# Sample units first in the retention stage, its routing over three prompt units, router products in two passes

## The chip, the cores and the metric

The kernel runs on one core of a Trainium2 chip. The metric is the device time of one execution in microseconds, the median over runs. TensorE (PE) multiplies matrices, VectorE (DVE) and ScalarE (ACT) work on elements, GpSimd (POOL) does small work and issues DMAs by its own queue, SyncE (SP) issues the loads of weights. All of them run their own queue of instructions and wait for one another by semaphores.

## What is computed

A trunk of two layers for two groups of rows with shared weights: a prompt of 256 rows and a sample of 512, each 1024 wide, in float32. Layer 0 mixes by retention, layer 1 by neighbourhood attention; behind each mixer stand a mixture of 16 experts, in which every expert chooses its rows, and a gated embedding.

```python
for i in range(DEPTH):
    hn = rms_norm(h, mix_norm[i])
    h = h + (retention_mixer(hn, ...) if i % 2 == 0 else neighbourhood_attention(hn, ...))
    h = h + expert_choice_moe(rms_norm(h, ffn_norm[i]), router_w[i], ...)
    h = h + per_layer_embedding(h, p[i], ...)
return rms_norm(h, final_norm)

def expert_choice_moe(h, router_w, w_gate, w_up, w_down):
    cap = EC_CAPACITY * n_tok // N_EXPERTS       # 32 of 256 prompt rows, 64 of 512 sample rows
    aff = softmax(xt @ router_w)
    gates, idx = top_k(aff.T, cap)               # per expert
    xe = xt[idx]                                 # gather
    ...                                          # SwiGLU, scaled by gates, added at idx
```

Retention has 4 heads (keys of 256, values of 512). For each head and each group it forms q and k (turned by rotary), v and a gate g from the normed rows, scores with a decay that depends on the head, outputs, a group norm, the gate, and a product with the output weights that is added to the residual.

## The kernel before

The stages follow one another: retention (0 to 682 us), routing and experts of layer 0 (to 1282), embedding, attention and its out-projection (to 1789), routing and experts of layer 1 (to 2394), embedding and final norm.

**Retention** runs over eight units, (head, group), listed in `UNITS` (line 33): group 0 is the prompt (2 tiles of 128 rows), group 1 the sample (4 tiles, `resid` 2 to 5). The order before is P0 S0 P1 S1 P2 S2 S3 P3, so prompt units stand between sample units, and the last one, `LAST`, is a prompt unit. A unit takes its weights in chunks of 1 MB (512 rows by 512 columns): `v0 v1 g0 g1`, then `qk0 qk1` of the *next* unit, then `o0 o1`. Each chunk goes through a relay: SP loads it into `raw` (L700), ScalarE rounds it to the high part (`split_ret`, L606), VectorE subtracts for the low part (`low_ret`, L615), and TensorE takes three products per tile and 128-column block, high by high, high by low and low by high (L1444). `raw` and `d_parts` are double: SP loads chunk c when VectorE has done chunk c-2, and ScalarE rounds chunk c when TensorE has finished chunk c-2.

Between chunks, in the order of the code, VectorE has the unit's other work: `decayed` (scores by the decay strip), `centred`, `gated`, `transposed`, `rotary(u+1)` behind the remainder of `o0`, and `added` (output products into `resid`, L1898). Where the next unit has another head than the one before (`new_head`), `strip(u+1)` (L1834 to L1836) stands behind the remainder of `o1` and `strip_exp` on ScalarE ahead of the rounding of `v0`; it is 128 x 896, for all rows of a head. With the order before this happens at units 0, 2, 4 and 6, three times between a sample and a prompt unit; between units 6 and 7 the head is the same.

**Routing** of a group: squares of the rows (ScalarE, L1017), `root` (GpSimd: rstd), `scaled` (VectorE, L1793: rows times rstd times gain, into `xn_mid` or `xn_late`), transposes on TensorE (`norm_columns`), the high part by ScalarE (`norm_high`, L1024), the low part by VectorE (`norm_low`, L1803), router products (`logits`, 24: eight blocks in three passes), copy, transposes back (`logit_tiles`), shift, exponential, sum and division (`normalised`), transposes (`affinities`), `by_expert`, and then rounds of `eight_best`, which each find eight of an expert's rows and strike them out (eight rounds for the sample, four for the prompt). The indices go by TensorE into `idx_t`; GpSimd gathers rows by them from `rows_normed` in memory (L907). Ahead of that `stored_group` has stored `rows_summed` (the residual) and `rows_normed` (`scaled`'s rows) through GpSimd's queue, one DMA per normed tile, and the gather waits until they have landed (`rows_stored`). The sample's routing of layer 0 lies in the last unit: its squares, transposes and products stand among that unit's chunks, its rounds run on from there past the unit's end. The prompt's routing of layer 0 starts when that unit ends. In layer 1 the order of out-projection and routing is given by `OUT_ORDER`: `out20` is the product of tile 2, half 0, `norm2` the transposes of tile 2.

At the start SP issues, in order, the first rows, `qk0` and `qk1`, the tables, `v0`, then `x_sample` (L733), then `v1`.

## Time and profile before

| | us |
|---|---|
| median of 3 runs (lowest, highest) | 2486.73 (2486.14, 2489.03) |
| the profiled execution | 2483.04 |
| its span, first to last instruction | 2481.3 |
| PE busy in the span | 2391.4 (96%) |
| DVE busy | 1717.5 (69%) |
| ACT busy | 1342.2 (54%) |
| POOL busy | 296.3 (12%) |
| 642 to 682.4 (last retention unit): PE busy, DVE busy | 39.10, 32.11 of 40.40 |
| 682.4 to 717.5 (routing 0): PE busy, mean granted clock | 21.04 of 35.10, 0.85 |
| 1789 to 1829 (routing 1): PE busy, mean granted clock | 20.50 of 40.00, 0.71 |

The profile is of one execution, and its times add up to its own time, not to the median. A timeline row has the start and the length of one instruction or of a run of like ones (`x24`), the engine, the line of the kernel, the tile written and those read, and in brackets how long the engine had stood idle and what it waited for. A wait for several things is put down to the one that came last. A row of `SPq` or a POOL row with DMA is an issue: its landing is in the table of DMA issues, as a median over those in the window.

### The profile page before, as it was taken

To read this page: it belongs to the slowest core of one execution; us is meant where nothing else is said; L and a number is where in the kernel's file an instruction comes from. 1 tells how busy PE (TensorE), PEld (TensorE's weight loads), DVE (VectorE), ACT (ScalarE), POOL (GpSimd) and SP (SyncE) were. 2 spreads that over 40 slices of the span, in tenths; PEclk is the share of its full clock that TensorE was granted. 3 is DMA by queue.
4 is the path that set the end of the run, shared out by engine and by line. 5 is a ranking of instruction groups with operands and counts; after the bars stand their busy time and mean duration, and the time that the engine had idled before them with its cause. 6 is when DMAs were issued, how large, how long until landed. Compare 5 with 4: busy or idle time off the path is not lost.

```text
span 2481.3 us, 33679 instructions
## 1 busy us (share of the span) xinstructions
PE 2391.4 (96%) x11982; PEld 1967.2 (79%) x11982; DVE 1717.5 (69%) x1845; ACT 1342.2 (54%) x1454; POOL 296.3 (12%) x360
## 2 busy tenths in 40 slices
PE   8999999999979999999999999998879999999997
PEld 6878788677768888888878888887668888888876
DVE  6455455345779888888866556555478888888864
ACT  4223223122457777777764444444247777777762
POOL 1000000000111111111111101000111111111011
PEclk9999999999989999999999999998989999999999
DMA  6424324222499999999970523232399999999941
GB/s 236 127 71 137 112 89 141 68 92 86 170 360 399 389 389 390 396 391 394 359 184 22 138 84 93 90 89 77 120 343 394 395 390 390 389 396 394 345 135 43
DMA packets 210962, 577.28 MB, mean 233 GB/s; under 512 B 24385, under 2 KB 65857, under 8 KB 210753
## 3 DMA queue, kind: packets, MB, share of 16 engines
q1 hardware_dynamic: 193584, 526.35, 56.7%
q0 software_dynamic: 17296, 49.83, 7.9%
q8 instruction: 54, 0.88, 0.2%
q14 instruction: 28, 0.22, 0.0%
HBM read 547.80 MB, written 30.43 MB: 233 GB/s over the span
## 4 chain that ended last, share of the span: by engine, by line
PE 91%; DVE 3%; DMA 3%; ACT 1%; issue 1%; POOL 0%; SPq 0%; DVEq 0%; POOLq 0%; ACTq 0%
PE bank L1558 42%; PE bank L1444 37%; PE bank L1373 5%; PE bank L1381 4%; PE bank L1746 2%; PE bank L1726 1%; DMA rows_normed<-xn_late 1%; DVE d_parts L615 1%; DMA m_x<-rows_normed,idx_t 0%; DMA resid<-in_x_sample 0%; DMA rows_summed<-m_y,idx_out 0%; DMA raw<-in_ret_w_in 0%; DVE top_i L1946 0%; DVE m_at L1948 0%; DMA resid<-rows_summed 0%
## 5 line engine op out<-in xcount | busy, mean ns | idle before, releaser
L2080 DVE TENSOR_TENSOR w_parts<-wt,w_parts 128x2048 fp32r<-128x2048 f32 x384 | 874.5, 2289 | 134.7 <-ACT w_parts L1135 125.8
L1135 ACT CAST w_parts<-wt 128x2048 fp32r<-128x2048 f32 x384 | 734.3, 1913 | 195.9 <-PE bank L1558 185.4
L1558 PE MATMUL bank<-w_parts,m_xt 128*128 128x512 f32 x2976 | 689.3, 390 | 2.1 <-ACT m_y L1193 2.1
L1558 PEld LDWEIGHTS bank<-w_parts,m_xt 128*128 128x128 f32 x2976 | 556.1, 188 | 117.5 <-issue 2.9
L1444 PE MATMUL bank<-d_parts,xt 128*128 128x512 f32 (+1 forms) x1872 | 388.7, 364 | 5.0 <-DVE d_parts L615 5.0
L1558 PE MATMUL bank<-w_parts,m_hidt 128*128 128x512 f32 x1632 | 383.4, 394 | 2.8 <-DVE m_hidt L2072 2.8
L1444 PEld LDWEIGHTS bank<-d_parts,xt 128*128 128x128 f32 x1872 | 316.4, 190 | 62.2 <-issue 7.0
L1558 PEld LDWEIGHTS bank<-w_parts,m_hidt 128*128 128x128 f32 x1632 | 306.4, 189 | 66.5 <-issue 3.3
L615 DVE TENSOR_TENSOR d_parts<-raw,d_parts 128x512 fp32r<-128x512 f32 (+1 forms) x168 | 216.9, 1299 | 166.6 <-ACT d_parts L606 166.1
L606 ACT CAST d_parts<-raw 128x512 fp32r<-128x512 f32 (+1 forms) x168 | 183.8, 1105 | 245.8 <-PE bank L1444 237.2
L1444 PE MATMUL bank<-xt,d_parts 128*128 128x256 f32 (+1 forms) x1536 | 284.7, 341 | 8.4 <-DVE d_parts L615 3.1
L1444 PEld LDWEIGHTS bank<-xt,d_parts 128*128 128x128 f32 x1536 | 235.5, 190 | 39.6 <-issue 9.3
L1444 PE MATMUL bank<-e_w,xt 128*128 128x512 f32 x576 | 133.6, 391 | 0.0
L1444 PE MATMUL bank<-d_parts,r_ot 128*128 128x512 f32 x576 | 132.2, 390 | 0.0
L1444 PEld LDWEIGHTS bank<-d_parts,r_ot 128*128 128x128 f32 x576 | 107.6, 188 | 22.9 <-DVE r_ot L1891 0.3
L1444 PEld LDWEIGHTS bank<-e_w,xt 128*128 128x128 f32 x576 | 107.3, 188 | 21.9
L1325 ACT ACTIVATE n_p<-n_s,nmx 128x256 f32<-128x256 f32 (+1 forms) x96 | 52.4, 546 | 82.7 <-DVE nmx L2252 70.1
L907 POOL DMA_INDIRECT m_x<-rows_normed,idx_in x26 | 86.5, 3326 | 21.9 <-POOL idx_in L904 19.5
L904 POOL COPY idx_in<-idx_t 96x1 uint32 x26 | 19.6, 755 | 531.5 <-PE bank L1373 531.5
L860 POOL TENSOR_SCALAR meansq<-mv 128x1 f32<-128x1 f32 x24 | 4.6, 190 | 552.0 <-DVE mv L1871 552.0
L1381 PE MATMUL bank<-r_v,r_s 128*128 128x512 f32 x160 | 70.2, 593 | 0.0
L1106 ACT ACTIVATE r_tmp<-bank 128x512 f32<-128x512 f32 x24 | 14.4, 599 | 102.9 <-PE bank L1444 102.9
(186 smaller groups left out, 2064.6 us busy)
## 6 DMA issues: line engine op xcount, KB each, us to landing
wt<-in_exp_w_gate SPq DMA_DIRECT2D x128, 1024.0 KB, 12.9
wt<-in_exp_w_up SPq DMA_DIRECT2D x128, 1024.0 KB, 12.8
wt<-in_exp_w_down SPq DMA_DIRECT2D x128, 1024.0 KB, 12.4
raw<-in_ret_w_in SPq DMA_DIRECT2D x32, 1024.0 KB, 5.1
raw<-in_na_w_in SPq DMA_DIRECT2D x24, 1024.0 KB, 5.4
raw<-in_ret_w_in SPq DMA_DIRECT2D x32, 512.0 KB, 4.6
raw<-in_ret_w_out SPq DMA_DIRECT2D x16, 1024.0 KB, 5.2
raw<-in_ple_w_gate SPq DMA_DIRECT2D x8, 1024.0 KB, 8.5
```

Source lines behind the costliest of these rows:

```text
L606: nc.scalar.copy((d_parts[:, b, 0, :] if dst is None else dst)[:, cols], raw[:, b, cols]).then_inc(part_h, 1)
L615: nc.vector.tensor_tensor(low[:, cols], raw[:, b, cols], high[:, cols].bitcast(F32), ALU.subtract)\
L907: nc.gpsimd.indirect_dma_start(out=m_x[:, :], out_offset=None, in_=rows_normed[l], in_offset=bass.IndirectOffsetOnAxis(ap=rows, axis=0)).t ...
L1135: nc.scalar.copy(w_parts[c % RING][:, 0, :], wt[:, place // 2, place % 2 * 2048:place % 2 * 2048 + 2048])\
L1325: nc.scalar.activation(n_p[:, u % 2, 0:w], n_s[:, u % 2, 0:w], ACT.Exp, bias=nmx[:, u % 2:u % 2 + 1], scale=-1.0, accum_out=den[:, t % 2, ...
L1373: last = nc.tensor.transpose(b[:, c * w:(c + 1) * w], src, ident[0:k, 0:k])
L1381: last = nc.tensor.matmul(b[0:m, 0:n], x, y, start=(c == 0), stop=(c == len(lhs) - 1))
L1444: ins = nc.tensor.matmul(b[0:m, 0:rhs.shape[-1]], lhs, rhs, start=(first and j == 0 and wk == xk == 0), stop=(last and j == tiles - 1 and ...
L1558: last = nc.tensor.matmul(b[:, :], lhs[x][:, 2 * k + j, :], w[:, part, j, f * HALF:(f + 1) * HALF], start=(k == j == 0 and x == part == 0) ...
L1726: last = nc.tensor.matmul(b[:, 0:nk * P], n_qk[qk][rows, h // 2, t * P:(t + 1) * P], n_qk[kk][rows, 2 + h // 2, k0 * P:(k0 + nk) * P], sta ...
L1746: last = nc.tensor.matmul(o_bank[:, h * NA_DH:(h + 1) * NA_DH], n_pt[:, v % 2, k * P:(k + 1) * P], n_v[:, k0 + k, h * NA_DH:(h + 1) * NA_D ...
L2080: v.tensor_tensor(w_parts[c % RING][:, 1, :], wt[:, k // 2, k % 2 * 2048:k % 2 * 2048 + 2048], w_parts[c % RING][:, 0, :].bitcast(F32), AL ...
```

## The change

It has five parts.

1. The units' order becomes P0 S0 S1 S2 S3 P3 P2 P1. Unit 5, `ROUTED`, is the first after the sample's last. Strips are now made for units 0, 2, 3, 4, 6 and 7, counted by `strips(u)`; the last two stand between prompt units.
2. The sample's routing of layer 0 moves into units 5 to 7: squares, transposes and products in unit 5, exponential, affinities and rounds 0 to 3 of the top-8 in unit 6, rounds 4 to 7 in unit 7.
3. Norms 1 and 4 transpose `resid` itself; the gain is multiplied into the router's weights once (`rw_gain`, a new load at c == 8 and one multiply in unit 1), and rstd is the scale of the exponential (one instruction per tile). `scaled` is then only needed for the stores. `xn_mid` has four buffers for six tiles: tiles 4 and 5 take those of 2 and 3 and wait on VectorE until the stores of these have landed (`sample_first`).
4. `rw_parts` holds the high and low part of the weights side by side, 32 columns, so that two passes of eight products (high and low rows) give all, and `logit_tiles` adds the halves by a product with `two`.
5. The load of `x_sample` is issued at c == 4, behind `v1`'s chunk, instead of c == 3. Squares of norms 1 and 4 stand behind the roundings, `keep_busy` of 20 products ahead of the prompt's transposes is gone, and `OUT_ORDER` and the order on VectorE in layer 1 follow.

```diff
-UNITS = [(0, 0), (0, 1), (1, 0), (1, 1), (2, 0), (2, 1), (3, 1), (3, 0)]
+UNITS = [(0, 0), (0, 1), (1, 1), (2, 1), (3, 1), (3, 0), (2, 0), (1, 0)]
+ROUTED = 5
...
-OUT_ORDER = ["out20", "out30", "out21", "out31", "out40", "norm2", "out41", "norm3", "out50", "norm4", "out51", "out00",
-             "norm5", "out10", "lg1", "out01", "lt1", "aff1", "out11", "norm0", "norm1"]
+OUT_ORDER = ["out20", "out30", "out21", "out31", "out40", "norm2", "out41", "norm3", "out50", "out51", "norm4", "norm5",
+             "out00", "lg1", "lt1", "out10", "aff1", "out01", "out11", "norm0", "norm1"]
...
-                if c == 3:
+                if c == 4:
                     sp.dma_start(resid[:, 2:TT, :], x_sample[0].rearrange("(t p) d -> p t d", p=P)).then_inc(x_in[1], 16)
...
+                    stored = sample_first[t - 2] if l == 0 and t in (2, 3) else done
-                    pool.dma_start(by_tile(rows_normed[l])[t - a], normed(m, t)).then_inc(done, 16)
+                    pool.dma_start(by_tile(rows_normed[l])[t - a], normed(m, t)).then_inc(stored, 16)
...
-                nc.scalar.activation(x, x, ACT.Exp).then_inc(moe_exp[l], 1)
+                act.wait_ge(norm_rs[n], nth(n, GROUP_TILES[g][-1]))
+                for t in GROUP_TILES[g]:
+                    nc.scalar.activation(m_lg[l][:, t, :], m_lg[l][:, t, :], ACT.Exp, scale=rstd[:, t:t + 1])\
+                        .then_inc(moe_exp[l], 1)
...
             for t in range(2):
+                norm_high(1, t)
+            for t in range(2):
                 squares(1, t)
-            for t in range(2):
-                norm_high(1, t)
...
+                for j in range(DT):
+                    for k in range(2):
+                        last = nc.tensor.matmul(b[0:2 * EXPERTS, 0:n], rw_parts[:, l, j, :], xt[k][:, j, first:first + n],
+                                                start=(j == k == 0), stop=(j == DT - 1 and k == 1))
...
-            keep_busy("route0", ("n1", 0, 0), 20)
             norm_columns(1, (0, 1))
...
+                if n == 1 and t >= 2:
+                    dve.wait_ge(norm_rs[n], 4)
+                    if t >= 4:
+                        dve.wait_ge(sample_first[t - 4], 16)
...
+                if u == ROUTED + 1:
+                    normalised(0, 1)
+                    for t in (4, 5):
+                        scaled(1, t)
                 low_ret("g0", u)
```

SP's queue at the start of the program: `raw` is a weight chunk (the 512-wide ones are v0, v1, g0, g1), `resid<-in_x_sample` the load of the sample's rows. Before:

```order
L729 DMA cos_t<-in_rope_cos 128x512
L730 DMA sin_t<-in_rope_sin 128x512
L731 DMA r_diff<-in_row_minus_col 128x896
L700 DMA raw<-in_ret_w_in 128x4x512
L733 DMA resid<-in_x_sample 128x4x1024
L700 DMA raw<-in_ret_w_in 128x4x512 x3
L700 DMA raw<-in_ret_w_in 128x4x256 x4
L735 DMA mask<-in_col_mask 128x1408
```

After:

```order
L757 DMA cos_t<-in_rope_cos 128x512
L758 DMA sin_t<-in_rope_sin 128x512
L759 DMA r_diff<-in_row_minus_col 128x896
L728 DMA raw<-in_ret_w_in 128x4x512 x2
L761 DMA resid<-in_x_sample 128x4x1024
L728 DMA raw<-in_ret_w_in 128x4x512 x2
L728 DMA raw<-in_ret_w_in 128x4x256 x4
L763 DMA mask<-in_col_mask 128x1408
```

The load of the sample's rows has moved behind one more chunk, v1.

VectorE between the last two units, from the end of rotary (`r_qk`): `d_parts` rows are the remainders of o1, v0, v1 and so on, `resid` rows are `added`, `xn_mid` rows are `scaled`. Before (unit 6, sample, into unit 7, prompt, same head):

```order
L1852 TENSOR_TENSOR r_qk<-r_tmp 128x256
L615 TENSOR_TENSOR d_parts<-raw,d_parts 128x2048
L1898 TENSOR_TENSOR resid<-resid,bank 128x512 x4
L615 TENSOR_TENSOR d_parts<-raw,d_parts 128x2048
L1898 TENSOR_TENSOR resid<-resid,bank 128x512 x4
L1793 SCALAR_TENSOR_TENSOR xn_mid_68<-resid,rstd,gain 128x1024
L615 TENSOR_TENSOR d_parts<-raw,d_parts 128x2048
L1793 SCALAR_TENSOR_TENSOR xn_mid_69<-resid,rstd,gain 128x1024
L615 TENSOR_TENSOR d_parts<-raw,d_parts 128x2048
```

After (unit 6, prompt, into unit 7, prompt, another head); `top_v`, `top_i` and `m_at` are one round of the top-8, `r_strip` ends the strip:

```order
L1907 TENSOR_TENSOR r_qk<-r_tmp 128x256
L2000 MAX top_v<-m_at_105 16x8
L2001 MAX_INDEX top_i<-top_v,m_at_105 16x8
L2003 MATCH_REPLACE m_at_105<-top_v,m_at_105 16x512
L628 TENSOR_TENSOR d_parts<-raw,d_parts 128x2048
L1889 TENSOR_SCALAR r_tmp<-r_diff,lg 128x896
L1890 TENSOR_SCALAR r_tmp<-r_diff,lg 128x896
L1891 TENSOR_TENSOR r_strip<-r_tmp 128x896
L1953 TENSOR_TENSOR resid<-resid,bank 128x512 x2
L628 TENSOR_TENSOR d_parts<-raw,d_parts 128x2048
L1953 TENSOR_TENSOR resid<-resid,bank 128x512 x2
L2000 MAX top_v<-m_at_105 16x8
```

A round now stands ahead of the remainder of o1, a strip behind it, and another round ahead of v1's; the scalings have gone from here.

ScalarE at the end of the last unit and in the routing of layer 0: first the rounding of o1, `xn_mid,sumsq` are squares, `xt` the roundings of the transposed rows, `m_at` the copy of the router's products, `m_lg` the exponential. Before:

```order
L606 CAST d_parts<-raw 128x2048
L1017 ACTIVATE xn_mid_66,sumsq<-resid 128x1024
L1017 ACTIVATE xn_mid_67,sumsq<-resid 128x1024
L1024 CAST xt_52<-bank 128x4x128 x4
L1049 COPY m_at_106<-bank 16x256
L1055 ACT_TABLE_LOAD
L1055 ACTIVATE m_lg_110<-m_lg_110 128x32
```

After:

```order
L619 CAST d_parts<-raw 128x2048
L1060 CAST xt_52<-bank 128x4x128 x4
L1053 ACTIVATE xn_mid_66,sumsq<-resid 128x1024
L1053 ACTIVATE xn_mid_67,sumsq<-resid 128x1024
L1085 COPY m_at_104<-bank 32x256
L1093 ACT_TABLE_LOAD
L1093 ACTIVATE m_lg_108<-m_lg_108,rstd 128x16 x2
```

The squares, on which rstd, `scaled` and the stores wait, have moved behind the roundings.

## Rows read from the trace of the kernel before

**Rows 1.** page, part 4: the chain that ended last, by engine
```profile
PE 91%; DVE 3%; DMA 3%; ACT 1%; issue 1%; POOL 0%; SPq 0%; DVEq 0%; POOLq 0%; ACTq 0%
```

**Rows 2.** timeline 12 to 45, all engines: start us, us, engine, line, op, tiles [idle before <-releaser]
```profile
16.09 0.51 SPq L733 DMA_DIRECT2D resid<-in_x_sample  x1
...
20.25 25.19 SPq L700 DMA_DIRECT2D raw<-in_ret_w_in  x5
...
37.61 2.29 DVE L615 TENSOR_TENSOR d_parts<-raw,d_parts 128x2048 fp32r<-128x2048 f32 x1
...
39.96 5.32 PE L1444 MATMUL bank<-d_parts,xt 128*128 128x512 f32 x13 [4.46 <-DVE d_parts L615]
```

**Rows 3.** DMA issues, 12 to 32: queue, op, count, KB each, median us to landing
```profile
raw<-in_ret_w_in SPq DMA_DIRECT2D x3, 1024.0 KB, 5.1
resid<-in_x_sample SPq DMA_DIRECT2D x1, 2048.0 KB, 11.2
```

**Rows 4.** timeline 600 to 642, TensorE, VectorE and ScalarE, unit 6 into 7
```profile
604.09 6.00 PE L1444 MATMUL bank<-xt,d_parts 128*128 128x256 f32 x48
...
609.01 0.42 DVE L1845 TENSOR_TENSOR r_tmp<-bank,cos_t 128x256 f32<-128x256 f32 x1
...
609.92 21.95 PE L1444 MATMUL bank<-d_parts,r_ot 128*128 128x512 f32 x96
610.12 1.91 ACT L606 CAST d_parts<-raw 128x2048 fp32r<-128x2048 f32 x1 [3.36 <-PE bank L1444]
...
614.00 2.29 DVE L615 TENSOR_TENSOR d_parts<-raw,d_parts 128x2048 fp32r<-128x2048 f32 x1
```

**Rows 5.** timeline 183 to 192, VectorE and ScalarE, a new head's strip
```profile
185.18 0.68 DVE L1834 TENSOR_SCALAR r_tmp<-r_diff,lg 128x896 f32<-128x896 f32 x1
...
187.74 0.95 ACT L1044 ACTIVATE r_strip<-r_strip 128x896 f32<-128x896 f32 x1 [5.43 <-DVE r_strip L1836]
```

**Rows 6.** timeline 668 to 690, VectorE and TensorE, end of the last unit
```profile
670.64 0.66 PE L1373 MATMUL bank<-ident,r_og 128*128 128x128 f32 x4 [1.30 <-DVE r_og L1883]
671.10 0.67 DVE L1945 MAX8 top_v<-m_at 16x8 f32<-16x512 f32 x1
...
673.37 0.69 DVE L1891 TENSOR_TENSOR r_ot<-bank,r_ot 128x512 fp32r<-128x512 f32 x1
```

**Rows 7.** DMA issues, 630 to 720, the rows_normed of layer 0
```profile
rows_normed<-xn_mid POOLq DMA_DIRECT2D x6, 512.0 KB, 11.1
```

**Rows 8.** timeline 682 to 709, ScalarE, VectorE, GpSimd and TensorE, routing 0
```profile
682.64 1.06 ACT L1017 ACTIVATE xn_mid<-resid 128x1024 f32<-128x1024 f32 x1 [8.92 <-DVE resid L1898]
...
685.48 2.48 DVE L1793 SCALAR_TENSOR_TENSOR xn_mid<-resid,rstd,gain 128x1024 f32<-128x1024 f32 x2
685.69 0.77 POOL L890 DMA_DIRECT2D rows_summed<-resid  x1
...
687.52 2.27 ACT L1024 CAST xt<-bank 128x512 fp32r<-128x512 f32 x4 [2.68 <-PE bank L1373]
...
688.26 0.53 POOL L894 DMA_DIRECT2D rows_normed<-xn_mid  x1 [0.63 <-DVE xn_mid L1793]
...
692.89 4.50 PE L1444 MATMUL bank<-xt,rw_parts 128*16 128x256 f32 x24 [3.78 <-DVE xt L1803]
...
707.14 0.16 DVE L1962 CAST idx_t<-bank 96x16 uint32<-96x16 f32 x1
...
708.34 2.99 POOL L907 DMA_INDIRECT m_x<-rows_normed,idx_t  x1 [19.55 <-issue]
```

**Rows 9.** DMA issues, 688 to 689, the prompt's last normed tile
```profile
rows_normed<-xn_mid POOLq DMA_DIRECT2D x1, 512.0 KB, 14.0
```

**Rows 10.** timeline 1766 to 1820, TensorE and GpSimd, layer 1
```profile
1769.70 5.67 PE L1444 MATMUL bank<-xt,rw_parts 128*16 128x512 f32 x24
...
1782.81 0.60 PE L1425 MATMUL bank<-ident,m_lg 128*16 128x128 f32 x4 [1.65 <-DVE m_lg L1924]
...
1819.32 2.98 POOL L907 DMA_INDIRECT m_x<-rows_normed,idx_t  x1 [24.00 <-DMA rows_normed<-xn_late]
```

More of the change, by code:

```diff
@@ L148, in norm_keys, with strips @@
     return [(f"n{n}", t, c) for t in tiles for c in range(2)]
+def strips(u):
+    return sum(new_head(k) for k in range(u + 1))
 def ret_keys():
@@ L358, in build @@
         mask = sb("mask", [P, MASK_W], BF16)
-        rw_parts = [sb(f"rw_parts{k}", [P, 2, DT, EXPERTS], F32R) for k in range(2)]
+        rw_parts = sb("rw_parts", [P, 2, DT, 2 * EXPERTS], F32R)
+        rw_gain = sb("rw_gain", [P, 2, DT])
+        two = sb("two", [2 * EXPERTS, EXPERTS])
         sumsq = sb("sumsq", [P, 8])
@@ L655, in norm_phase, with added_up @@
             return "naout" if n == 4 else "route0" if n == 1 and t < 2 else "ret"
+        def added_up(eng, n, t):
+            for f in range(2):
+                if n == 1:
+                    drained(eng, "ret", ("out", LAST, t, f) if t < 2 else ("out", ROUTED - 1, t - 2, f))
+                else:
+                    drained(eng, "naout", ("out", t, f))
         def norm_key(n, t, c):
```

248 lines of the change are left out of this document (142 added, 106 removed).

## The prediction

> **What bounds the kernel now.** I read the chain of work that ended last first: TensorE carries 91% of it [rows 1], so a wait of ScalarE, VectorE or a queue counts only where TensorE then stands still. Next come the places where TensorE does stand still and the change has an edit: the second weight chunk of the program, where it idles 4.46 us behind VectorE [rows 2]; the last retention unit [rows 6]; and the two routings, where it waits first for the index chain and the gather of layer 0 [rows 8], and for a store in layer 1 [rows 10]. Between these, in retention, the reader is to see a relay for each 1 MB chunk of weights: ScalarE rounds it (1.91), VectorE takes the remainder (2.29), TensorE multiplies. A sample unit multiplies for 21.95/2 = 11.0 us per output chunk [rows 4]; a prompt unit has half the rows, hence 5.5 us. So behind a sample unit the relay has 11 us for each chunk, behind a prompt unit 5.5. The change puts three prompt units in a row, and puts the strip of a new head and the sample's top-8 into them.
>
> The sum is made against the profiled execution, 2483.04 us; the median of the runs shown is 2486.73, 3.7 above it, which is added at the end.
>
> **1. Start: x_sample behind v1's chunk.** Now x_sample (2 MB) is issued at 16.09 and lands 11.2 us later, at 27.3; v1's chunk is issued at 20.25 [rows 2, 3]. TensorE starts v1 at 39.96, which is 12.7 after that landing: squares, rstd, two scalings, rotary, and only then the remainder of v1 at 37.61, all in VectorE's order, which the change leaves. After the change x_sample is issued behind v1's chunk, at about 20.25+0.4, and queues behind its 1 MB. A 1 MB chunk takes 5.1 from issue [rows 3], so v1's lands at about 25.5; x_sample's 2 MB, which needed 11.2 with 1 MB of v1 beside the second half, need an estimated 5.5 to 6 behind it: 31.0 to 31.6, 4.0 later. TensorE is busy nearly without a gap from there to the last unit, so nothing takes it up: **+4.0** (2.5 if the chunk overlaps more, 4.6 if v1 issues late).
>
> **2. Router products, two passes for three.** The sample's 24 products took 5.67 us in layer 1, in the same shape [rows 10]; 16 take 3.8: **-1.85** in unit 5 (layer 1 is in step 6). The extra multiply, the wider copy and the four exponents are small and lie on VectorE and ScalarE beside TensorE's work; the new router-gain load is a few KB. At nothing; without cover some 0.5.
>
> **3. From unit 5 to 6 (prompt to prompt, new head).** Count from the end of qk1, as at 604.09+6.00 = 610.1 [rows 4]: there VectorE's rotary ends 3.9 later and the remainder of o1 6.2 later (614.00+2.29). Unit 5 has the 3.8 us of logits before o0, and ScalarE copies the logits before it rounds o1, so o1 is ready at about +8.6 and o0 covers it (3.8+5.5 = 9.3). Then the strip: 187.74-185.18 = 2.56, its exponential 0.95 [rows 5], rounding of v0 1.91, remainder 2.29: ready at 8.6+7.7 = 16.3, while o1 ends at 9.3+0.5 (logit transposes)+5.5 = 15.3 at the latest, 14.7 at the earliest: 1.0 to 1.6. In the kernel before the same chain lay under 11-us chunks of a sample unit. v1 of unit 6 waits 0.65 more, since two scalings (2.48 for two [rows 8]) stand ahead of its remainder. Ahead of g0's remainder VectorE now waits for a thing it never waited for: scaled tiles 4 and 5 reuse the buffers of 2 and 3, so the stores of those must have landed. The six normed tiles of layer 0 land 11.1 us after issue in the median [rows 7], with stores of the residual ahead of them; alone, a store can't be much quicker than a 1 MB chunk's 5.1. At 6.5 the wait is covered to within 0.1, at 10 it costs 3. I take 0.8. Sum **+3.0** (2.3 to 5.1).
>
> **4. Units 6 and 7: five of the eight top-8 rounds in the relay.** One round is 673.37-671.10 = 2.27 us [rows 6]. They stand where remainders are due. In unit 6: round 1 stands ahead of centring and gating; the transposes of the gated rows wait for it, 2.27 less 0.4 of slack: 1.85. Round 2 stands between rotary and the remainder of o1: ready 6.2+2.3 = 8.5 after qk1, o0 ends at 5.5 (no logits here): 3.1. The strip of the third head follows: 7.7 against o1's 5.5, 2.3. Round 3 ahead of v1's remainder: 0.35. In unit 7, rounds 5 and 6 stand around gating and transposes, where the kernel before had rounds too and TensorE waited 1.30 [rows 6]: 1.4 more. Sum 1.85+3.1+2.3+0.35+1.4 = **+9.0** (5 if engines run further ahead than I count, 11 if not).
>
> Standing still has a second price: after the idle time at the start, 13 products of 512 columns took 5.32 us, 0.41 each [rows 2], against 21.95/96 = 0.23 [rows 4]: that is the lower clock, 1.2 for 2.4 GHz. Waits of 2 to 3 us lie at that border: **+1** (0 to 4).
>
> **5. Routing 0.** What follows the last unit's end, T0 = 682.4 (0.2 before the first squares, 682.64 [rows 8]): sixteen products for 24 on half the columns, no transposes behind scaling, and only the prompt's own rounds after; the transposes no longer wait for rstd and scaling. My count of VectorE's queue brings the index tile from T0+24.9 (707.14+0.16) to about T0+16.7: -8.2. But the gather also needs the stores of the normed rows, and these move the other way. Squares stood first, at 682.64, and now stand behind the four roundings that ended at 687.52+2.27 = T0+7.4 and, freed of scaling, will end at about T0+3.1: the 1 MB store, issued at T0+3.3, goes at T0+6.15, 2.9 later. The last normed tile, issued at T0+5.9 (688.26), stands behind the shifted logits: about T0+12. It landed 14.0 us after its issue [rows 9], at T0+19.9, because it queued behind the 1 MB; both together need from the first issue 19.9-3.3 = 16.6. So T0+6.15+16.6 = T0+22.7 is the earliest, and the gather goes at about T0+23.6, against T0+25.9 (708.34): **-2.3**. Bounds: -8.2 if landing does not bind; +1.4 if the last tile again needs 14.0 from its own issue.
>
> A page bears on this. The Trainium skill, "DMA: Bandwidth & Descriptors", section "Anatomy of one DMA — SWDGE (gpsimd) path", fits such a transfer with 2.0 us plus its bytes at 436 GB/s: my estimate from it is 3.2 us for a 0.5 MB tile. By that rule the stores would never bind. The trace does not agree: 11.1 and 14.0 us [rows 7, 9], with the weight loads of the experts in flight. The same page, "Queues, rings and completion order", has each DMA engine take packets in turn from the queues that have work, which fits a store that gets its half only while weights stream.
>
> **6. Layer 1.** Out-projection ends some 2.4 earlier: 1.85 of products again, 1.65 where TensorE waited for the sample's affinities [rows 10], less 1.1 for the copy and transposes that now follow at once. Routing 1 however already ends in a store: GpSimd stood 24.00 us for rows_normed [rows 10] before the gather. Its first store moves behind the roundings as in step 5, by some 3 us, its last by 6, and a sample tile's store falls into the same burst: landing +1.3 to +3.3 after the end of the stage. Net **-0.5** (-2 to +2).
>
> **Sum:** +4.0 -1.85 +3.0 +9.0 +1 -2.3 -0.5 = +12.35; 2483.04+12.35+3.7 = **2499**.
>
> **Rivals.** (a) *Not slower: the stores land early.* If 0.5 MB landed in about 5 us, as a lone load does [rows 3], the index chain alone would bind: -8.2 in routing 0, no wait in step 3 (-0.7), and in routing 1 the gather would follow the index tile, about 7 us before the present landing, -9.2 with the 2.4. Sum: 4.0-1.85+2.3+9.0+1-8.2-9.2 = -3; 2484, within 0.2%. It decides where landing falls under 5 us. For it: issued later, they find part of the experts' weights landed. Against: the landings of 14.0 and 24 us [rows 9, 10] show these loads fill the DMA engines past T0+20 in both routings. The fit of the Trainium skill named in step 5 would give this rival. (b) *The waits of steps 3 and 4 don't form*, because the relay runs a chunk ahead: only the top-8 around gating and half the strips cost, 4 in all with no clock loss. For it: in unit 7 of before TensorE stood still 1.30 at one place only, although rounds and scalings stand there too [rows 6]. Sum: 4.0-1.85+4-2.3-0.5 = +3.4; 2490. Against it: each chunk's buffer is freed only when TensorE has finished the chunk two before, so the rounding can't start early: that of o1 starts at 610.12, as qk1 ends [rows 4]. (c) *Larger:* each of three waits over 2 us is followed by products at 0.41, some 1.5 us each, and raw chunks are late because the sample's 4 MB of stores now fall into prompt units, whose relay has about 1 us to spare: +4 and +4 on the forecast, 2507. (d) *The routing isn't shortened at all:* +1.4 in step 5; 2503, inside the forecast's range.
>
> **How the numbers follow.** Forecast with (d) 0.57 (2493 to 2504); (a) 0.11; (b) 0.13; (c) 0.19. A measurement of this kernel tells 0.2%, 5 us, from no change: 2481.8 to 2491.7. Faster than that needs (a) and most of (b) together: 0.09. Same: the rest of (a) and most of (b): 0.15. Slower: 0.76. The range leaves out the lower half of (a) and the upper tail of (c): 2487 to 2508.
>
> **What would show it.** TensorE starts v1 near 44; its first products in units 6 and 7 (o1, v0, v1) show idle time ended by VectorE's remainders, 2 to 3 us each; the retention stage ends some 14 us later; the gather of routing 0 is released by a store, not by the index tile; routing 1 takes as long as before. I am wrong if units 5 to 7 show no idle time on TensorE, if the index tile releases the gather, or if x_sample lands before 29.

## The result, and the profile after

The changed kernel takes 2498.03 us in the median of 6 runs (2493.93 to 2500.41), the kernel before 2488.08 beside it (2486.14 to 2489.55): a ratio of 1.0039 with a 95% interval of 1.0026 to 1.0052. It is slower by 10 us, where 12.35 was forecast; the time lies one microsecond from the predicted 2499, partly because the kernel before ran 1.35 us slower here than the 2486.73 that the forecast started from.

The two profiled executions are 17.4 us apart, not 10: that of after took 2500.41, the slowest of its six, and that of before 2483.04, faster than all of its six. A second series of the changed kernel (`e0_after` below) has a profile of 2497.68, exactly its median. By stages, from the profiles (us; a stage ends where its last product makes way for the next: T0 is the end of retention, T1 that of the out-projection of layer 1):

| | before | after | `e0_after` |
|---|---|---|---|
| retention, to T0 | 682.4 | 696.9 | 696.1 |
| routing 0, T0 to the first expert's product | 35.1 | 35.3 | 35.7 |
| experts and embedding of layer 0 | 649.9 | 652.1 | 653.3 |
| attention and out-projection, to T1 | 421.5 | 421.8 | 419.3 |
| routing 1, T1 to the first expert's product | 39.5 | 39.9 | 40.0 |

All that is large lies in retention. It is 14 us there in these profiles and less in the medians: the first products run slower in some executions, which costs the kernel before 3 us (T0 is 685.4 in `e11_before_held` below, with its retention) and the changed one next to nothing (695.8 in `e4_squares`). Experts and embedding are left alone by the change, and their 2 to 3 us are a difference between executions: in `e10_x_late_alone`, which has the code of before in them, they take 653.3.

**The start.** Timeline of after, 12 to 45: start, length, engine, line, tiles, in brackets idle time before and its cause; these answer to [rows 2].

```profile
20.50 0.61 SPq L761 DMA_DIRECT2D resid<-in_x_sample  x1
...
40.54 2.29 DVE L628 TENSOR_TENSOR d_parts<-raw,d_parts 128x2048 fp32r<-128x2048 f32 x1
...
42.88 7.85 PE L1495 MATMUL bank<-d_parts,xt 128*128 128x512 f32 x24 [7.55 <-DVE d_parts L628]
```

x_sample is now issued at 20.50 and landed 9.7 us later, at 30.2; v1 starts at 42.88 where it started at 39.96, and TensorE stood still 7.55 us where it stood still 4.46.

**From unit 5 to 6.** Timeline of after, VectorE, ScalarE and TensorE: the remainder of o1, the strip, its exponential, the remainder of v0, v0's products, and the scaling of tile 4.

```profile
583.27 2.29 DVE L628 TENSOR_TENSOR d_parts<-raw,d_parts 128x2048 fp32r<-128x2048 f32 x1 [2.22 <-ACT d_parts L619]
585.48 0.68 DVE L1889 TENSOR_SCALAR r_tmp<-r_diff,lg 128x896 f32<-128x896 f32 x1
...
588.04 0.96 ACT L1080 ACTIVATE r_strip<-r_strip 128x896 f32<-128x896 f32 x1 [3.58 <-DVE r_strip L1891]
...
590.83 2.29 DVE L628 TENSOR_TENSOR d_parts<-raw,d_parts 128x2048 fp32r<-128x2048 f32 x1 [1.11 <-ACT d_parts L619]
...
593.17 11.55 PE L1495 MATMUL bank<-d_parts,xt 128*128 128x512 f32 x48 [0.34 <-DVE d_parts L628]
...
600.93 2.49 DVE L1848 SCALAR_TENSOR_TENSOR xn_mid<-resid,rstd,gain 128x1024 f32<-128x1024 f32 x2 [1.42 <-DMA rows_normed<-xn_mid]
```

The strip's chain is as long as counted (o1 ready 8.6 us after the end of qk1 at 576.9, v0 at 16.2), but TensorE waits only 0.34 for it. (In the kernel before, the strips of units 2, 4 and 6 all followed a sample unit; that of unit 6 stood between two of them, not between a sample and a prompt unit.) VectorE did wait for a store, 1.42 us; TensorE did not, since the products of v and the scores covered it.

**Units 6 and 7.** Timeline of after; these answer to [rows 4] and [rows 6].

```profile
622.85 0.66 PE L1415 MATMUL bank<-ident,r_og 128*128 128x128 f32 x4 [1.59 <-DVE r_og L1938]
...
635.28 5.63 PE L1495 MATMUL bank<-d_parts,r_ot 128*128 128x512 f32 x24
...
639.35 0.68 DVE L2000 MAX8 top_v<-m_at 16x8 f32<-16x512 f32 x1
...
641.63 2.29 DVE L628 TENSOR_TENSOR d_parts<-raw,d_parts 128x2048 fp32r<-128x2048 f32 x1
...
643.98 7.35 PE L1495 MATMUL bank<-d_parts,r_ot 128*128 128x512 f32 x24 [3.07 <-DVE d_parts L628]
...
651.52 11.42 PE L1495 MATMUL bank<-d_parts,xt 128*128 128x512 f32 x48 [0.20 <-DVE d_parts L628]
...
680.59 1.32 PE L1415 MATMUL bank<-ident,r_og 128*128 128x128 f32 x8 [1.58 <-DVE r_og L1938]
...
683.13 13.97 PE L1495 MATMUL bank<-d_parts,r_ot 128*128 128x512 f32 x48 [1.23 <-issue]
```

Here the reader is to see the forecast's main term: rotary, then a round of the top-8 at 639.35, then the remainder of o1 at 641.63, and TensorE idle for 3.07 us behind it. And a second thing: the 24 products behind that wait take 7.35 us, against 5.63 for the 24 before it. The strip's own wait, at v0 of unit 7, is 0.20. The gated rows' transposes wait 1.59 and 1.58 (before: 1.30, once), o0 of unit 7 another 1.23, and the 48 products behind these take 13.97 instead of 11.28. The view by windows of after, for both stretches (columns: stretch and length, busy us and count of TensorE, its weight loads, VectorE, ScalarE and GpSimd, granted clock, DMA share, GB/s), puts this down to the clock, granted at 0.77 and 0.79 of full speed, so at 1.2 GHz for nearly half of the time; for the 24 products before the wait it is 1.00.

```profile
635.28:640.90 5.62, 5.62 (x26) 4.33 (x24) 5.31 (x14) 3.19 (x2) 0.00 (x0) 1.00 0.61 194
643.98:651.33 7.35, 7.34 (x24) 5.57 (x24) 5.76 (x6) 2.74 (x2) 0.00 (x0) 0.77 0.47 149
683.13:697.10 13.97, 13.97 (x50) 11.25 (x51) 8.64 (x15) 1.20 (x1) 0.00 (x0) 0.79 0.39 151
```

**Routing 0.** Timeline of after, ScalarE, GpSimd, VectorE and TensorE; these answer to [rows 8].

```profile
697.58 2.09 ACT L1060 CAST xt<-bank 128x512 fp32r<-128x512 f32 x4 [13.25 <-PE bank L1415]
...
699.55 1.07 ACT L1053 ACTIVATE xn_mid<-resid 128x1024 f32<-128x1024 f32 x1
...
703.58 0.77 POOL L922 DMA_DIRECT2D rows_summed<-resid  x1
...
706.28 0.53 POOL L927 DMA_DIRECT2D rows_normed<-xn_mid  x1 [1.37 <-DVE xn_mid L1848]
...
713.61 0.16 DVE L2017 CAST idx_t<-bank 96x16 uint32<-96x16 f32 x1
...
720.80 2.99 POOL L940 DMA_INDIRECT m_x<-rows_normed,idx_t  x1 [13.99 <-DMA rows_normed<-xn_mid]
...
729.32 1.54 PE L1415 MATMUL bank<-ident,m_x 96*128 96x96 f32 x8 [11.70 <-DMA m_x<-rows_normed,idx_t]
...
732.24 13.36 PE L1609 MATMUL bank<-w_parts,m_hidt 128*128 128x512 f32 x48 [1.38 <-DVE m_hidt L2136]
```

The index tile comes at T0+16.8, 8.1 us earlier than before, and the gather is not released by it but by a store (13.99 us of idle time `<-DMA rows_normed`), at T0+23.9. The DMA issues of after, 697 to 735 (KB each, median us to landing), answer to [rows 9]:

```profile
rows_summed<-resid POOLq DMA_DIRECT2D x1, 1024.0 KB, 11.0
rows_normed<-xn_mid POOLq DMA_DIRECT2D x2, 512.0 KB, 13.2
```

### The profile page after: what moved, and what is told of

Read it like the earlier page. It is cut to its first block, busy times and chain, and to the rows that moved or that the text cites. A ratio compares the mean times of both kernels' runs of the same rounds, so it can differ in the third digit from the quotient of the medians.

```text
span 2498.7 us, 33635 instructions
## 1 busy us (share of the span) xinstructions
PE 2395.2 (96%) x11942; PEld 1972.5 (79%) x11942; DVE 1722.2 (69%) x1852; ACT 1347.3 (54%) x1466; POOL 299.3 (12%) x361
## 4 chain that ended last, share of the span: by engine, by line
PE 89%; DVE 4%; DMA 3%; ACT 2%; issue 1%; POOL 0%; SPq 0%; DVEq 0%; POOLq 0%; ACTq 0%
PE bank L1609 42%; PE bank L1495 35%; PE bank L1415 5%; PE bank L1423 4%; PE bank L1796 2%; DVE d_parts L628 1%; PE bank L1776 1%; DMA rows_normed<-xn_late 1%; ACT d_parts L619 1%; DMA m_x<-rows_normed,idx_t 1%; DMA rows_normed<-xn_mid 1%; DMA rows_summed<-m_y,idx_out 0%; PE bank L1457 0%; DMA resid<-in_x_sample 0%; DMA raw<-in_ret_w_in 0%
## 5 line engine op out<-in xcount | busy, mean ns | idle before, releaser
L1495 PE MATMUL bank<-xt,d_parts 128*128 128x512 f32 (+1 forms) x1536 | 284.6, 341 | 8.4 <-DVE d_parts L628 3.1
L1495 PEld LDWEIGHTS bank<-xt,d_parts 128*128 128x128 f32 x1536 | 235.5, 190 | 39.5 <-issue 9.2
L1060 ACT CAST xt<-bank 128x512 fp32r<-128x512 f32 x72 | 37.9, 597 | 72.4 <-PE bank L1415 72.4
L1146 ACT ACTIVATE r_tmp<-bank 128x512 f32<-128x512 f32 x24 | 14.4, 599 | 101.5 <-PE bank L1495 101.5
```

The lines of the kernel that those rows point to most:

```text
L1060: nc.scalar.copy(xt[0][:, 4 * c:4 * c + 4, t * P:(t + 1) * P], b[:, :].rearrange("p (f n) -> p f n", f=4)).then_inc(norm_hi[n], 1)
L1495: ins = nc.tensor.matmul(b[0:m, 0:rhs.shape[-1]], lhs, rhs, start=(first and j == 0 and wk == xk == 0), stop=(last and j == tiles - 1 and ...
```

## The experiments

Ratios are to runs of the kernel before on the same chip, with 95% intervals; "beside" means against `e0_after`. The runs were made on three chips (`e0` to `e3`, `e4` to `e7`, `e8` to `e11`), on which the kernel before took 2486.13, 2486.49 and 2485.41; a difference of a microsecond between these groups says nothing.

### The changed kernel again: e0_after

> The changed kernel as it is, beside the edits of it below. Both theories: 0.3 to 0.5% over the kernel before, 2496 to 2500 where that has 2488; first products of v1 near 42.9, end of retention near 697, first expert product of layer 0 near 732. If the 17 us between the two profiles shown are more than the change costs, its profile here ends some us earlier, with the difference in embedding and attention, which the change leaves alone.

2497.68 us, 1.0043 (1.0030 to 1.0056). v1 starts at 42.96, T0 is 696.1, the first expert starts at 731.8. The profile confirms the reading of the two profiles: 2.7 us less than the first one of after, 2.5 of it in attention and out-projection.

### One part undone: x_sample first (e1_x_first)

```diff
-                if c == 4:
+                if c == 3:
                     sp.dma_start(resid[:, 2:TT, :], x_sample[0].rearrange("(t p) d -> p t d", p=P)).then_inc(x_in[1], 16)
```

> One part undone: x_sample is issued ahead of v1's chunk again. My theory (the load's place in the queue sets the first wait, and nothing later takes it up): v1 starts 2.9 us earlier, near 40.0, the end of retention and all behind it by the same, total -3 against the changed kernel. Rival (later waits or the clock take it up): v1 starts earlier, but the end of retention moves by less than 1 us, total 0.

2495.97, 1.0034 (1.0021 to 1.0048): 1.7 us beside, and the intervals overlap. The trace is sharper than the totals: the qk0 chunk of unit 5 starts at 497.87 where `e0_after` has 500.81, and o1 of unit 6 at 641.58 where it has 644.54, 2.95 earlier at both places. (v1 itself starts at 40.97, 2.0 earlier than the 42.96 there, and its 24 products take 7.37 instead of 8.30.) Then the last 48 products of unit 7 take 14.03 us here and 12.53 there, and 1.5 of it is lost again. So the load's place costs 2 to 2.9 us and no later stage takes it up; what differs behind is the rate of the products.

### The same part alone in the kernel before: e10_x_late_alone

```diff
-                if c == 3:
+                if c == 4:
                     sp.dma_start(resid[:, 2:TT, :], x_sample[0].rearrange("(t p) d -> p t d", p=P)).then_inc(x_in[1], 16)
```

> The kernel before with one part of the change alone: x_sample issued behind v1's chunk. By the step on the start: v1's first product 2 to 4 us later than in the kernel before, the end of retention later by the same 3, total +3 (+0.12%). If later stages take it up: 0.

2490.16, 1.0015 (1.0004 to 1.0025), clear of no change. Timeline of this kernel, TensorE: v1's products at the start, as in [rows 2],

```profile
42.88 7.71 PE L1444 MATMUL bank<-d_parts,xt 128*128 128x512 f32 x24 [7.68 <-DVE d_parts L615]
```

and the gated rows' transposes of the last unit:

```profile
673.46 0.66 PE L1373 MATMUL bank<-ident,r_og 128*128 128x128 f32 x4 [1.30 <-DVE r_og L1883]
```

v1 starts at 42.88, to the digit as in the changed kernel, and the last unit's transposes come at 673.46, 2.8 us later than in [rows 6], behind the same wait of 1.30. The start's term is shown from both sides, at the size of 2.9, for executions whose first 96 products run at the full clock (11.74 us here and in before). The profiles show that this varies. Where these products take 14.3 to 14.4 us, at a granted clock of 0.74, v1 starts at 42.33 (`e7_all`) and 42.35 (`e11_before_held`) with x_sample first, and at 42.93 (`e4_squares`) with x_sample late: 0.6 apart. A slow start hides most of what the late load costs; the two don't add up.

### Rounds behind the remainders: e2_rounds

```diff
-                low_ret("qk0", u + 1)
                 if u == ROUTED + 1:
                     eight_best(0, 1, 1)
+                low_ret("qk0", u + 1)
...
                 low_ret("qk1", u + 1)
+                if u == ROUTED + 1:
+                    eight_best(0, 1, 2)
                 transposed(u, nt - 1)
                 low_ret("o0", u)
                 rotary(u + 1)
-                if u == ROUTED + 1:
-                    eight_best(0, 1, 2)
```

Rounds 3, 5 and 6 move in the same way behind the remainders of v1, g1 and o1 of unit 7.

> Five of the eight rounds of the sample's top-8 stand behind a remainder where they stood ahead of one: round 1 behind that of g1, round 2 behind that of qk1, round 3 behind that of v1, round 5 behind that of g1 of unit 7, round 6 behind that of o1. My theory (rounds in the relay's way make TensorE wait, and each wait is paid twice because the products behind it run at the lower clock): the waits of 1.59, 3.07, 1.58 and 1.23 us in units 6 and 7 fall to 1 in sum, products at the lower clock (24 in 7.35 and 48 in 13.97 us) come back to 5.6 and 11.3, a wait of up to 2 us for the strip appears at v0 of unit 7; end of retention -7 (-5 to -9), total the same. Rival (the sample's stores slow the raw loads, rounds don't matter): waits of the same size remain, ended by ScalarE waiting for raw; total within 2 us of the changed kernel.

2490.38, 1.0016 (1.0008 to 1.0025): 7.3 us beside, as expected; T0 comes 8.6 earlier, 1.2 of it ahead of the edit (qk0 of unit 5 starts at 499.61, in `e0_after` at 500.81) and 7.4 behind. Timeline of this kernel, TensorE, units 6 and 7:

```profile
639.23 5.74 PE L1495 MATMUL bank<-d_parts,r_ot 128*128 128x512 f32 x24 [0.78 <-DVE d_parts L628]
646.78 11.22 PE L1495 MATMUL bank<-d_parts,xt 128*128 128x512 f32 x48 [1.82 <-DVE d_parts L628]
...
675.60 0.66 PE L1415 MATMUL bank<-ident,r_og 128*128 128x128 f32 x4 [1.09 <-DVE r_og L1938]
676.45 11.15 PE L1495 MATMUL bank<-d_parts,r_ot 128*128 128x512 f32 x48 [0.20 <-issue]
```

The wait at o1 is 0.78 instead of 3.07, its products take 5.74 instead of 7.35, and now the strip's wait shows at v0 of unit 7: 1.82 us. It had been there all the time, under the slow products of o1. In after, no rounding behind 600 us waited for a raw chunk, and the waits go when the rounds are moved; so the rival (stores that slow the loads) falls. (Here one rounding, at 652.89, does wait 5.99 us for a chunk, and TensorE does not wait for it.)

### Strips early: e3_strips

```diff
                 low_ret("qk1", u + 1)
+                if u >= ROUTED and new_head(u + 1):
+                    dve.wait_ge(ret_og, tiles_before(u) + nt)
+                    strip(u + 1)
                 transposed(u, nt - 1)
...
+                if ROUTED <= u < LAST and new_head(u + 1):
+                    strip_exp(u + 1)
                 split_ret("o1", u)
```

> The strips of units 6 and 7 are made behind the remainder of qk1, some 8 us earlier, and their exponentials ahead of the rounding of o1. My theory as the trace of the changed kernel has it: the strip chain is 7.5 us long and lies under an o1 that takes 7.35 at the lower clock, so only the waits of 0.34 and 0.20 us go: end of retention -0.5 (0 to -1). As the prediction had it (strips cost 1.6 and 2.3 us by themselves): -4. With the rounds moved as well it should be worth 2 more.

2496.70, 1.0039 (1.0026 to 1.0053), 1.0 beside, T0 1.0 earlier, 0.7 counted from unit 5's qk0. The waits of 0.34 and 0.20 go, and a new one of 0.69 comes at o1 of unit 5. By themselves the strips cost next to nothing here, because the slow products of o1 in unit 6 cover their chain. The prediction added round and strip; where o1 runs at the full rate behind its wait, both waits do stand side by side (`e5_hold`, below).

### Filling the waits: e6_fill

```diff
+                    if u == ROUTED + 1 and f == 1:
+                        keep_busy("ret", ("out", u, 0, f), 20)
+                    if u == LAST and f == 0:
+                        keep_busy("ret", ("out", u, 0, f), 8)
...
+                        if u == LAST:
+                            keep_busy("ret", ("tr", u, t - 1), 10)
                         gated(t - 1)
```

> TensorE gets empty transposes in three of the waits of units 6 and 7: 20 ahead of o1 of unit 6, 10 ahead of the gated rows and 8 ahead of o0 of unit 7; no wait is taken away. If the lower clock behind the waits is a price of its own: o1 of unit 6 takes 5.6 instead of 7.35, but the strip's chain, 7.5 us, then makes v0 of unit 7 wait 2 us, so nothing is won there; o0 and o1 of unit 7 take 11.3 instead of 12.5 to 14.0: total -1 to -3. If the clock is no cause: products as before and total 0 to +1.

2498.80, 1.0051 (1.0034 to 1.0069). Timeline of this kernel, TensorE:

```profile
640.40 2.35 PE L1430 MATMUL bank<-ident 128*128 128x128 f32 x20
643.62 5.74 PE L1495 MATMUL bank<-d_parts,r_ot 128*128 128x512 f32 x24 [0.88 <-DVE d_parts L628]
651.18 11.42 PE L1495 MATMUL bank<-d_parts,xt 128*128 128x512 f32 x48 [1.82 <-DVE d_parts L628]
...
682.80 11.29 PE L1495 MATMUL bank<-d_parts,r_ot 128*128 128x512 f32 x48 [0.36 <-issue]
```

In the trace all of it came: o1 takes 5.74 instead of 7.35, v0 waits 1.82 for it, and the last 48 products take 11.29. The lower clock behind these waits is thus a price of its own: 1.6 to 1.7 us for the 24 products of o1, 1.2 to 2.7 for the last 48, in five of the six executions in which the waits stand unfilled (after, `e0`, `e1`, `e3`, `e4`). The sixth is `e5_hold`, whose retention is that of after. Its timeline, TensorE, o1 of unit 6 and v0 of unit 7:

```profile
644.61 5.78 PE L1497 MATMUL bank<-d_parts,r_ot 128*128 128x512 f32 x24 [3.06 <-DVE d_parts L628]
652.17 12.80 PE L1497 MATMUL bank<-d_parts,xt 128*128 128x512 f32 x48 [1.78 <-DVE d_parts L628]
```

There o1 runs at the full rate behind the same wait, with nothing filled, the strip's wait of 1.78 comes out, and the slow products are those of v0 behind it: 12.80 instead of 11.42, at a granted clock of 0.87. The last 48 take 11.28. So a wait of this length is not followed by the lower clock each time, and the one execution of the filled kernel shows that the full rate can be had, not that filling always gives it. Counted from unit 5's qk0, T0 comes 1.2 us earlier than in `e0_after` (194.0 against 195.2). But the total shows no gain; 1 to 2 us lie inside the spread of the medians. Whether the total gained is open.

### Squares first again: e4_squares

```diff
             for t in range(2):
-                norm_high(1, t)
-            for t in range(2):
                 squares(1, t)
+            for t in range(2):
+                norm_high(1, t)
...
+            for t in range(2):
+                scaled(1, t)
             for t in range(2):
                 norm_low(1, t)
-            scaled(1, 0)
             shifted_logits(0, 0)
-            scaled(1, 1)
             normalised(0, 0)
```

and so in layer 1.

> One part undone: in both routings the prompt's squares stand ahead of the roundings again, and both scalings directly behind, so the stores of residual and normed rows are issued 3 (first) and 4 to 8 us (last) earlier after the stage's end; the index tile comes some 3 us later. Theory A (a store's landing is counted from its issue): gather of layer 0 near T0+21 where the changed kernel has T0+24, gather of layer 1 4 us earlier; total -5 to -7 against the changed kernel. Theory B (the landing is set by when the experts' weights have come in, whatever the issue): the stores take longer by what they are issued earlier, both gathers move by less than 1 us, total -1 to +1. Retention as in the changed kernel.

2496.75, 1.0041 (1.0024 to 1.0057): no difference beside. In routing 0 the index tile (T0+20.4) now releases the gather at T0+21.6, 1.3 earlier than `e0_after` has it; in routing 1 the last store is issued at T1+6 instead of T1+14, and the gather goes at T1+31.0 in both. So B holds in layer 1: landing there is not counted from the issue. In layer 0 it is neither; the issue helps until the later index tile binds. And the gather that goes 1.3 earlier takes 9.9 us and lands at T0+31.5, where it landed at T0+32.2 in the kernel before.

### Weight loads held until the stores have landed: e5_hold

```diff
+                    if c == 4:
+                        sp.wait_ge(rows_out[l], 16 * 2)
                     if c == 6:
                         sample_stored(sp, l)
```

> The changed kernel, but SyncE issues the weight loads of the first expert from the fifth on only when the prompt's normed rows have landed, in both layers. If the weight loads set the landing (my theory): the last normed tile lands in 6 to 9 us instead of 14 and more, the index tile releases the gather near T0+18 in layer 0 (was T0+24) and T1+26 in layer 1 (was T1+31); the first experts start 5 us earlier in each, total -8 to -11. If a store takes its time whatever else runs: landings as before, gathers as before, and weights later: total 0 to +5.

2496.31, 1.0041 (1.0026 to 1.0057): 1.4 us beside, inside the spread, where 8 to 11 had been expected. The DMA issues of this kernel, 700 to 716, in routing 0:

```profile
rows_summed<-resid POOLq DMA_DIRECT2D x1, 1024.0 KB, 4.5
rows_normed<-xn_mid POOLq DMA_DIRECT2D x2, 512.0 KB, 4.0
m_x<-rows_normed,idx_t POOLq DMA_INDIRECT x1, 10.9
```

The first half of my theory is shown: without the loads beside them the normed rows land in 4.0 us, not 13.2, and the gather goes at 715.69, right behind the index tile. The Trainium skill ("DMA: Bandwidth & Descriptors", section "Anatomy of one DMA — SWDGE (gpsimd) path") fits a transfer with 2.0 us plus its bytes at 436 GB/s, from which 3.2 us is an estimate for such a store. With the weights out of the way the trace comes near it (4.0); with 400 GB/s of loads beside the store it is off by a factor of four (13.2). The second half fell: the gather itself now takes 10.9 us (6.2 in the kernel before, 8.5 and 9.9 in the changed one's two profiles), since the held loads run beside it. First expert's product: 2.4 us earlier in layer 0, 1.2 in layer 1, where 5 each had been expected.

### All mended: e7_all, and the same without held loads: e9_nohold

`e1_x_first`, `e3_strips` and `e5_hold` together, with the rounds placed so that they don't meet the strips: 0 and 1 in unit 6 (behind scores and behind g1), 2 to 6 in unit 7 (behind v1, scores, g1, o1 and the first additions), 7 behind `norm_low` of routing 0. Of the rounds:

```diff
             low_ret("v1", LAST)
+            eight_best(0, 1, 2)
             low_ret("g0", LAST)
             decayed(LAST)
-            eight_best(0, 1, 4)
+            eight_best(0, 1, 3)
             low_ret("g1", LAST)
+            eight_best(0, 1, 4)
             low_ret("o0", LAST)
```

`e9_nohold` leaves out the hold:

```diff
-                    if c == 4:
-                        sp.wait_ge(rows_out[l], 16 * 2)
```

> The new order of units and the two passes kept, with x_sample first, the strips early, the top-8 rounds behind remainders (0 and 1 in unit 6, 2 to 6 in unit 7, 7 in routing 0), and the weight loads held until the prompt's normed rows have landed. If each cause adds up as measured alone (start -2.9, rounds -8.6, strips with rounds moved -2, held loads -8 to -11): 21 to 25 under the changed kernel, 2473 to 2477, 0.4 to 0.6% under the kernel before. If the held loads bring nothing: -12, 2485, no difference from the kernel before.

> As the run with all causes mended, but no weight load is held. It tells what held loads brought there: route 0 as in the changed kernel, gather near T0+23 (18 with held loads), first expert near T0+35 (31), layer 1 +1: total +3 to +5 against the run with all mended, 2484 to 2486, no measurable difference from the kernel before: the mended change by itself then wins about 1 us, the products saved.

`e7_all`: 2481.21, 0.9978 (0.9967 to 0.9989), 5 us under the kernel before: the fastest of all, 16.5 under the changed kernel where 21 to 25 had been expected. `e9_nohold`: 2485.23, 0.9994 (0.9985 to 1.0002), no different from the kernel before. So start, rounds and strips account for 12 us, the whole loss; in `e9_nohold` T0 is 682.5, where the kernel before has 682.4. And its index tile comes 8 us earlier than before, and that brings nothing: gather at T0+23.0, first expert at T0+35.2. Holding loads brings 4 in the medians; the two intervals overlap, and the traces of the two routings say the same. (In the profiled execution of `e7_all` T0 is 686.0: its first 96 products took 14.3 us instead of 11.7, at a granted clock of 0.74 instead of 1.00, and v1 starts 2.4 later, which is no part of the edit; from T0 on, routing 0 is 4.2 us shorter than in `e9_nohold`, and routing 1 1.6.) Timeline of `e7_all`, routing 0:

```profile
702.51 0.16 DVE L2021 CAST idx_t<-bank 96x16 uint32<-96x16 f32 x1
...
703.71 2.99 POOL L942 DMA_INDIRECT m_x<-rows_normed,idx_t  x1 [7.80 <-issue]
...
714.14 1.54 PE L1419 MATMUL bank<-ident,m_x 96*128 96x96 f32 x8 [7.62 <-DMA m_x<-rows_normed,idx_t]
...
717.06 8.18 PE L1613 MATMUL bank<-w_parts,m_hidt 128*128 128x512 f32 x28 [1.38 <-DVE m_hidt L2141]
```

### Loads held until the gather has landed: e8_gather

```diff
                     if c == 4:
-                        sp.wait_ge(rows_out[l], 16 * 2)
+                        sp.wait_ge(moe_rows[l], 16)
                     if c == 6:
                         sample_stored(sp, l)
-                    if c == 10:
-                        sp.wait_ge(moe_rows[l], 16)
```

against `e7_all`.

> As the run with all causes mended, but the weight loads from the fifth on are held until the first gather has landed, not only until the stores have. With the loads held for the stores alone, stores landed in 4.0 to 4.5 us, but the gather took 10 us beside the loads instead of 6. If that is contention moved on: the gather takes about 6 us, the first expert's products start 4 us earlier after the stage's end in layer 0 (31 to 27) and 4 to 5 in layer 1 (38.7 to 34), total -6 to -9 against the run with all mended, near 2474. If instead the held loads are then late for the first expert, TensorE waits for up-weights in it, and the total is the same or worse.

2493.24, 1.0029 (1.0020 to 1.0039): 12 us slower than `e7_all`, 8 slower than `e9_nohold`. Timeline of this kernel, TensorE, routing 0 and the first expert:

```profile
706.92 1.54 PE L1417 MATMUL bank<-ident,m_x 96*128 96x96 f32 x8 [3.52 <-DMA m_x<-rows_normed,idx_t]
709.85 12.81 PE L1611 MATMUL bank<-w_parts,m_hidt 128*128 128x512 f32 x48 [1.38 <-DVE m_hidt L2139]
...
743.76 7.47 PE L1611 MATMUL bank<-w_parts,m_xt 128*128 128x512 f32 x24 [9.50 <-DVE w_parts L2147]
```

The gather takes 6.3 us and the first expert starts at T0+26.9, the 4 us earlier that were expected. Then TensorE waits 9.50 us in the middle of it, and 10.73 in layer 1, for weights that were held too long. The view by windows shows the cause (columns as above; DMA share and GB/s are the last two): for ten microseconds the DMA engines are busy for 0.24 of the time.

```profile
692.90:702.90 10.00, 9.49 (x72) 9.23 (x71) 8.34 (x24) 5.55 (x4) 2.31 (x1) 0.83 0.24 93
```

The same view of after, from ten microseconds behind its T0 (696.9) to thirty: the weights go on loading.

```profile
706.90:716.90 10.00, 9.07 (x71) 8.81 (x70) 5.86 (x22) 4.02 (x3) 0.00 (x0) 0.86 1.01 403
716.90:726.90 10.00, 0.71 (x7) 0.48 (x5) 6.28 (x3) 1.90 (x1) 5.13 (x7) 0.65 0.97 373
```

### The hold in the kernel before: e11_before_held

The same wait in the kernel before.

```diff
+                    if c == 4:
+                        sp.wait_ge(moe_rows[l], 16)
                     if c == 6:
                         sp.wait_ge(sample_out[l], 16 * 4)
-                    if c == 10:
-                        sp.wait_ge(moe_rows[l], 16)
```

> The kernel before, with the weight loads from the fifth on held until the first gather has landed. Its index tile comes at T0+24.9 in layer 0 and T1+26.9 in layer 1, where the changed kernel has T0+16.7 and T1+25. If the early index tile is what the change buys and contention hid it: here layer 0 wins little (stores had landed before the index tile anyway; the gather alone may come down from 6.2 to 5.5), layer 1 wins 2 to 4 (the gather there waits for a store 3 us longer than for the index tile): total -2 to -4, 2483 to 2485, clearly above the run with all mended and the gather alone. If holding loads is all there is to win, the total comes down to that run's.

2507.47, 1.0078 (1.0062 to 1.0094), 22 us slower. Here the gather lands 7.9 us later after T0 than in `e8_gather`, so the weights come later still: TensorE waits 9.16 and 8.55 us in the first expert. That expert starts 0.2 us earlier than without the hold in layer 0 and 2.6 in layer 1, which is what was expected of the gathers; what I left out is that held loads are owed. The run shows that this hold is dear; whether the milder one of `e7_all` would serve the kernel before was not tried.

## Why the prediction was right, step by step

Sum and sign held, by the mechanism that was named; sizes of single terms were off both ways, and that the total came within a few microseconds is partly luck: start, unit 5, waits and layer 1 were put some 7 us too high in sum, transposes, clock and routing 0 some 5 to 7 too low.

1. **Start, +4.0: measured +2.9** (42.88 against 39.96, kept at every later unit, shown by undoing it and by doing it alone), in executions whose first 96 products take 11.74 us; 0.6 where they take 14.3 to 14.4. x_sample landed 9.7 us after its issue, not 10.5 to 11: its 2 MB followed v1's chunk without a gap.
2. **Two passes, -1.85: measured -1.84** (16 products in 3.83 us). The transposes back, which are now products with `two`, take 1.06 instead of 0.42; I had counted them at 0.5, as if unchanged.
3. **Unit 5 to 6, +3.0: measured about 0.3.** The chain was right (16.2 us after qk1, counted 16.3). But o1 ends 15.9 after it, not 14.7 to 15.3, because the logit transposes took 1.06, and the store landed in 5 us and was covered.
4. **Units 6 and 7, +9.0: measured 6.4 in waits**: 1.59 at the gated rows (1.85), 3.07 at o1 (3.1), 0.2 for the strip at v0 (2.3), 1.5 more at unit 7's gated rows and o0 (1.4), nothing for round 3 (0.35). The mis-sized terms are the strip and the clock: **the lower clock, put at +1, is 1.7 in o1 and 1.2 to 2.7 in unit 7**, and the first of these hid the strip's wait. With the rounds moved the strip's 1.82 us came out, and in `e5_hold` 1.78.
5. **Routing 0, -2.3: measured +0.2 (+0.6 in `e0_after`).** Index tile T0+16.8 (16.7 forecast), gather T0+23.9 (23.6), released by the store. The step that failed is the one behind it: I left the gather at its 6.2 us, and it took 8.5 (9.9 in `e0_after`). It lands at T0+32, as before. The gathers that go at T0+21.6 (`e4_squares`), 22.9 (`e0_after`), 23.0 (`e9_nohold`), 23.9 (after) and 25.9 (before) take 9.9, 9.9, 9.3, 8.5 and 6.2 us, so all of them land between T0+31.5 and T0+32.8: the weight loads keep the DMA engines busy meanwhile (419 GB/s at 720.8 to 723.0 in after), and rows that are fetched sooner share them longer. `e5_hold` (10.9) and `e8_gather` (6.3) show the gather's time moving with the loads beside it.
6. **Layer 1, -0.5: measured -1.1 to -1.6**: out-projection 1.6 to 2.2 shorter (2.4 forecast), routing 0.4 to 0.5 longer (1.9).

The terms that were traced come to about 12 us in after. The start of v1 was forecast near 44 and came at 42.9, and of the three waits forecast at o1, v0 and v1 of 2 to 3 us only that at o1 came. In after, another 1.7 us of retention are spread over slightly slower products, 0.9 of them in v0 of units 6 and 7 (48 in 11.55 and 11.42, before 11.05); their cause stays open.

Of the rivals, (a) is refuted as a whole: even with early stores the gain was 2 and 1 us. (b) is refuted by the waits. (c) was half right: the clock, not the raw chunks. (d) was right that routing 0 isn't shortened, and the last normed tile did take 13.6 us from its own issue (14.0 before); but it was issued at T0+9.3, not T0+12, so the gather went when forecast, and what used up the gain was the gather.

## What to carry to other kernels

Ask of every step that is moved into a tighter stretch what due work it stands ahead of: five rounds of the top-8 cost 7 us more in front of the remainders than behind them. A chain that is made shorter is worth only what the last of the parallel chains gives up, and where all end in transfers that share saturated DMA engines, the gain comes from moving bytes out of the way in time, and too much of that is paid back later. A short wait of TensorE can have a second price behind it, and slow products can hide the next wait, so remove waits singly only with the next one in view.

## What was unexpected of the hardware

A 0.5 MB store by GpSimd's queue landed in 4.0 us beside no loads, 13.2 beside weight loads at 400 GB/s; a gather of 96 rows took 6.2 to 10.9 us in the same way. A wait of TensorE of 3.07 us, and a pair of 1.58 and 1.23 close together, were in five of six executions followed by slower products, in after with the granted clock at 0.77 and 0.79, that is at 1.2 instead of 2.4 GHz for nearly half of the time; in the sixth (`e5_hold`) the clock stayed at 1.00 behind both, and the slow products came behind a third wait of 1.78. Behind waits of 1.30 (before), 1.59 (after) and 1.82 us (`e2_rounds`) the products kept the full rate. The first 96 products of the program took 11.74 us in some executions and 13.1 to 14.4 in others, whatever the kernel. In attention and out-projection, which were the same in both, the two executions of the changed kernel differ by 2.5 us.
